# Order of work at eleven waits of TensorE in a float32 two-block transformer on one core

### Which function is being tuned?

```python
# layer 1: three branches (softmax attention "fox" and "mla", 8 heads each, and a scan "ssd", 16 heads)
hn = rms_norm(x, norm_mix_g);  u_mla, u_fox, u_ssm, u_gate = split(hn @ w_in)
y_a, y_b, y_c = mla(u_mla) @ w_br_mla, fox(u_fox) @ w_br_fox, ssm(u_ssm) @ w_br_ssm   # ssm ends in an rms_norm
g = sigmoid(u_gate + b_gate)
x = x + (g[0] * y_a + g[1] * y_b + g[2] * y_c) @ w_out
a = causal_dwconv(rms_norm(x, norm_ffn_g) @ w_up);  x = x + (silu(gate(a)) * val(a)) @ w_down
# layer a: a pooling mixer and 4 memory heads ("mema");  layer b: 12 stick-breaking heads ("sb"), 4 memory heads ("memb")
x = x + concat(mixer(rmsnorm(x)), softmax(q_mem @ mk.T) @ mv) @ w_out
x = x + (silu(gate(h)) * up(h)) @ w_down          # h = rmsnorm(x) @ w_gu
# stick-breaking: A[t,s] = sigmoid(z_ts) * prod over s < j < t of (1 - sigmoid(z_tj))
return rmsnorm(x, final_norm)
```

### Which lines change?

The list of steps changes in five places. In `ticks` (the heads mema, sb and memb) the turn C of the head before stands ahead of the values D of the pair before it. The norms m6 and m7 stand one head step later. Half of the second brs product stands ahead of the sum of the ssm norm. In layer b the fill of the head steps is dealt out anew: qq 1 and qq 2 are whole in one step, and three instead of two outb products are begun ahead. At the ffn1 and ffna norms the first half of the next weight split stands ahead of the last pair's high and low parts. Of the convolutional feed-forward's last two hidden chunks GpSimd does the first. At the end GpSimd does one of the four final multiplications, and the stores go in the order 0, 1, 3, 2. Seventeen instead of eleven warm-up matmuls run at the start.

```diff
--- before.py
+++ after.py
@@ -309,8 +309,8 @@
             out += starts(heads, t)
+            out += [("C", *heads[t - 1])] if 1 <= t <= n else []
             out += [("D", *heads[t - 2])] if t >= 2 and heads[t - 2][1] % 2 else []
-            out += [("C", *heads[t - 1])] if 1 <= t <= n else []
             out += [("B", *heads[t])] + ([("P", *heads[t])] if heads[t][0] in SOFTMAX else []) if t < n else []
@@ -347,7 +347,7 @@
             out += [("G", *heads[t + 1])] if t + 1 < n else []
-            out += {0: [("nm", "m6"), ("sq", "m7")], 1: [("nm", "m7")]}.get(t, [])
+            out += {1: [("nm", "m6"), ("sq", "m7")], 2: [("nm", "m7")]}.get(t, [])
             conv = [g for g in made if g[0] == "xbc"]
@@ -367,7 +367,7 @@
                       [("ssd", h) for h in range(SSM_H)])
-    st += [("g", "brs", 0), ("ns", "ssm", 3), ("nm", "ssm")] + [("g", "brs", n) for n in range(1, 4)]
+    st += [("g", "brs", 0), ("half", "brs", 1), ("ns", "ssm", 3), ("nm", "ssm")] + [("g", "brs", n) for n in range(1, 4)]
     st += late("ffn1", [("g", "out1", n) for n in range(4)]) + [("nm", "ffn1"), ("ffn", "1")]
@@ -386,10 +386,10 @@
-    more = [sum(both("kk", 1), []), *both("qq", 1), both("kv", 1)[0], both("kv", 1)[1] + both("kk", 2)[0],
-            both("kk", 2)[1] + both("qq", 2)[0], both("qq", 2)[1], *both("kv", 2), *both("qmb", 0)]
-    more += [[("ahead", i, m, 0)] for i in range(2) for m in range(2)]
-    more += [[("ahead", i, m, 4) for m in range(2)] for i in range(2)] + [[]]
+    more = [sum(both("kk", 1), []), sum(both("qq", 1), []), *both("kv", 1), *both("kk", 2), sum(both("qq", 2), []),
+            *both("kv", 2), *both("qmb", 0)]
+    more += [[("ahead", i, m, 0) for m in range(2)] for i in range(2)] + [[("ahead", 2, m, 0)] for m in range(2)]
+    more += [[("ahead", i, m, 4) for m in range(2)] for i in range(3)]
     heads = [("sb", h) for h in range(12)] + [("memb", h) for h in range(4)]
@@ -695,6 +695,7 @@
         tapped = sem("tapped")
+        pool_normed = sem("pool_normed")
         scaled, rest_copied = sem("scaled"), sem("rest_copied")
@@ -898,8 +899,8 @@
                         sp.dma_start(flat(mem2[:, :, :]), mem_d[:, :]).then_inc(mem2_here, 16)
-            for i in range(4):
-                sp.wait_ge(normed, NORMED["last"] + i + 1)
+            for n, i in enumerate((0, 1, 3, 2)):
+                sp.wait_ge(*((pool_normed, 1) if i == 2 else (normed, NORMED["last"] + n + 1)))
                 sp.dma_start(out[:, 2 * i * S:2 * (i + 1) * S], flat(x[:, 2 * i:2 * i + 2, :])).then_inc(stored, 16)
@@ -1147,7 +1148,7 @@
                 elif stage == "brs":
-                    last = feature3(stage, i, 256, two3, after("ssm") if i == 0 else None, (ssm_h, ssm_l))
+                    last = feature3(stage, i, 256, two3, after("ssm") if i == 0 else None, (ssm_h, ssm_l), half)
                 elif stage == "out1":
@@ -1400,7 +1401,7 @@
             pe.wait_ge(warm, 1)
-            for _ in range(11):
+            for _ in range(17):
                 mm(Ob[:, 0:P], pT[:, 0, 0:P], pT[:, 0, 0:P], start=True, stop=True)
@@ -1489,12 +1490,14 @@
-            def high(raw, q, wait_landed, wait_used=None):
+            def high(raw, q, wait_landed, wait_used=None, half=None):
...
                     act.wait_ge(*wait_used)
-                for a, e in halves_of(raw.shape[-1]):
+                for m, (a, e) in enumerate(halves_of(raw.shape[-1])):
+                    if half not in (None, m):
+                        continue
                     A(w_hi[:, q % 2, a:e], raw[:, a:e], ACT.Copy).then_inc(hi_ready, 1)
@@ -1503,13 +1506,13 @@
-            def splits(g, behind=None):
+            def splits(g, behind=None, half=None):
                 for key in split_at(g, behind):
...
                     high(ring[:, u % RING, 0:w[key[0]].shape[-1]], q, (landed[u % RING], 16 * (u // RING + 1)),
-                         used(BY_SPLIT[q - 2]) if q >= 2 else None)
+                         used(BY_SPLIT[q - 2]) if q >= 2 else None, half)
@@ -1619,6 +1622,12 @@
+            def split_behind(name, half):
+
+                for g, norm in LAST_PAIR.items():
+                    if norm == name:
+                        splits(g, True, half)
+
             def squares(name, i=None):
@@ -1626,6 +1635,8 @@
                     act.wait_ge(*wait)
+                if name in ("ffn1", "ffna") and i == 3:
+                    split_behind(name, 0)
                 if name in LATE and name not in ("x1", "ssm"):
@@ -1665,9 +1676,7 @@
                     n["wide"] += 1
-                    for g, norm in LAST_PAIR.items():
-                        if norm == name:
-                            splits(g, behind=True)
+                    split_behind(name, 1 if name in ("ffn1", "ffna") else None)
@@ -1931,14 +1940,17 @@
-            def low(raw, q, it, count):
+            def low(raw, q, it, count, half=None):
...
                 for m, (a, e) in enumerate(halves_of(raw.shape[-1])):
+                    if half not in (None, m):
+                        continue
                     dve.wait_ge(hi_ready, it * 2 * RING + (2 * count - 1 + m))
...
                         last.then_inc(head_low, 1)
-                last.then_inc(lo_ready, 1)
+                if half != 0:
+                    last.then_inc(lo_ready, 1)
@@ -1947,12 +1959,12 @@
-            def splits(g, behind=None):
+            def splits(g, behind=None, half=None):
                 for key in split_at(g, behind):
...
                         continue
-                    low(ring[:, u % RING, 0:w[key[0]].shape[-1]], q, 0, q + 1)
+                    low(ring[:, u % RING, 0:w[key[0]].shape[-1]], q, 0, q + 1, half)
@@ -2161,11 +2173,11 @@
-            def behind(name):
+            def behind(name, half):
...
                     if norm == name:
-                        splits(g, behind=True)
+                        splits(g, True, half)
@@ -2207,6 +2219,8 @@
                         dve.wait_ge(gained, i + 1)
+                        if i == 2:
+                            continue
                         V.tensor_tensor(x[:, 2 * i:2 * i + 2, :], x[:, 2 * i:2 * i + 2, :], factor(S), ALU.mult)\
@@ -2378,9 +2392,10 @@
                 if conv:
-                    dve.wait_ge(up_hid, NFF // RING * RING)
-                    for j in range(NFF // RING * RING, NFF):
-                        hidden(j, j % RING, j // RING)
+                    dve.wait_ge(hid_t, NFF - 1)
+                    dve.wait_ge(hid_high, NFF - 1)
+                    dve.wait_ge(up_hid, NFF - 1)
+                    hidden(NFF - 1, (NFF - 1) % RING, (NFF - 1) // RING)
@@ -2423,11 +2438,14 @@
                 elif s[0] == "sq" and len(s) == 3:
+                    early = s[1] in ("ffn1", "ffna")
+                    if early and s[2] == 3:
+                        behind(s[1], 0)
                     if s[1] not in ("x1", "ssm"):
...
                     if s[2] == 3:
-                        behind(s[1])
+                        behind(s[1], 1 if early else None)
                     if s[1:] == ("mixa", 3):
@@ -2506,6 +2524,11 @@
             for s in STEPS:
+                if s == ("nm", "last"):
+                    pool.wait_ge(gained, 3)
+                    pool.wait_ge(rstd_ready, len(NORM_AT))
+                    Q.tensor_tensor(x[:, 4:6, :], x[:, 4:6, :], rstd[:, 0:S].unsqueeze(1).to_broadcast([P, 2, S]), ALU.mult)\
+                        .then_inc(pool_normed, 1)
                 if s[0] == "G":
@@ -2513,6 +2536,7 @@
                             up(it * RING + u, u, it, base)
+                    up(NFF - 2, 0, NFF // RING, base)
```

### Where does the old version spend its time?

The page is one execution under the profiler, slowest core; times in us unless marked ns, Lnnn a source line. Parts: engine busy times, 40 slices in busy tenths (PEclk is TensorE's granted clock), DMA queues, the critical chain, the costliest instruction groups (busy, mean ns, idle before and its releaser), DMA issues.

```text
span 1105.9 us, 19448 instructions
## 1 busy us (share of the span) xinstructions
PE 1080.5 (98%) x7444; PEld 980.5 (89%) x7444; DVE 815.1 (74%) x1332; ACT 632.8 (57%) x1046; POOL 98.7 (9%) x112
## 2 busy tenths in 40 slices
PE   8999999999999999999999999999999999999997
PEld 8986999999999999988979888888899778888886
DVE  6856898668777999956765888876756447888654
ACT  6675767556657666644335655545567545555453
POOL 0000211056200333300000000000000000000000
PEclk9999999999999999999999999999999999999999
DMA  9345533455545556456426555445643036554451
GB/s 355 142 165 187 209 136 107 173 192 198 183 161 190 177 180 233 154 182 221 162 77 228 177 191 191 165 158 183 233 149 136 17 117 231 188 191 166 166 189 47
DMA packets 33899, 190.97 MB, mean 173 GB/s; under 512 B 3916, under 2 KB 7268, under 8 KB 16676
## 3 DMA queue, kind: packets, MB, share of 16 engines
q1 hardware_dynamic: 33252, 188.95, 48.4%
q10 hardware_dynamic: 576, 1.05, 0.3%
HBM read 187.86 MB, written 2.12 MB: 172 GB/s over the span
## 4 chain that ended last, share of the span: by engine, by line
PE 70%; DVE 16%; ACT 7%; issue 5%; DMA 1%; DVEq 1%; SPq 0%; ACTq 0%
PE bank L949 26%; PE bank L960 14%; PE bank L961 7%; DVE w_lo L1938 7%; DVE acc L2352 3%; PE S L960 3%; PE bank L1009 3%; ACT w_hi L1498 2%; PE O L960 2%; PE T L960 2%; PE S L961 2%; PE bank L1018 1%; PE O L1394 1%; PE O L961 1%; DVE pr L2332 1%
## 5 line engine op out<-in xcount | busy, mean ns | idle before, releaser
L1938 DVE TENSOR_TENSOR w_lo<-ring,w_hi 128x1024 fp32r<-128x1024 f32 (+2 forms) x354 | 379.3, 1113 | 97.9 <-ACT w_hi L1498 96.7
L1498 ACT ACTIVATE w_hi<-ring 128x1024 fp32r<-128x1024 f32 (+2 forms) x354 | 322.6, 961 | 192.7 <-PE bank L949 125.2
L949 PE MATMUL bank<-xhl,w_hi 128*128 128x256 f32 x1792 | 321.0, 282 | 1.9 <-DVE w_lo L1938 1.5
L949 PEld LDWEIGHTS bank<-xhl,w_hi 128*128 128x128 f32 x1792 | 273.4, 188 | 6.3 <-issue 4.9
L949 PE MATMUL bank<-xhl,w_lo 128*128 128x256 f32 x896 | 250.3, 279 | 0.0
L960 PE MATMUL bank<-hid,w_hi 128*128 128x512 f32 x528 | 184.9, 394 | 3.3 <-DVE w_lo L1938 2.9
L949 PEld LDWEIGHTS bank<-xhl,w_lo 128*128 128x128 f32 x896 | 168.8, 188 | 0.0
L961 PE MATMUL bank<-hid,w_lo 128*128 128x256 f32 x528 | 147.8, 280 | 0.0
L960 PE MATMUL bank<-xhl,w_hi 128*128 128x512 f32 x352 | 124.9, 392 | 1.3 <-DVE w_lo L1938 1.2
L960 PEld LDWEIGHTS bank<-hid,w_hi 128*128 128x128 f32 x528 | 99.2, 188 | 28.5 <-issue 6.0
L961 PE MATMUL bank<-xhl,w_lo 128*128 128x256 f32 x352 | 99.3, 282 | 0.0
(11 more groups left out here) (354 smaller groups left out, 1941.1 us busy)
## 6 DMA issues: line engine op xcount, KB each, us to landing
ring<-w_up SPq DMA_DIRECT2D x22, 1024.0 KB, 4.8
ring<-w_upa SPq DMA_DIRECT2D x22, 1024.0 KB, 4.8
ring<-w_upb SPq DMA_DIRECT2D x22, 1024.0 KB, 4.8
ring<-w_gate SPq DMA_DIRECT2D x12, 1024.0 KB, 4.9
ring<-w_down SPq DMA_DIRECT2D x16, 704.0 KB, 4.0
ring<-w_downa SPq DMA_DIRECT2D x16, 704.0 KB, 4.1
ring<-w_downb SPq DMA_DIRECT2D x16, 704.0 KB, 4.2
ring<-w_xbc SPq DMA_DIRECT2D x6, 1024.0 KB, 5.0
```

The lines of the kernel that those rows point to most:

```text
L949: last = mm(out, lhs, rhs, start=(start and k == 0 and (a, b) == (0, 0)), **kw, stop=(whole and k == ks[-1] and (a, b) == (1, 0)))
L1498: A(w_hi[:, q % 2, a:e], raw[:, a:e], ACT.Copy).then_inc(hi_ready, 1)
L1938: last = V.tensor_tensor(w_lo[:, q % 2, a:e], raw[:, a:e], w_hi[:, q % 2, a:e], ALU.subtract)
```

### What were the times without the change?

| what | value |
|---|---|
| time, median of 3 | 1108.15 us |
| the profiled execution's own time | 1107.72 us |
| its span in the trace | 1105.9 us |
| granted TensorE clock, mean | 0.997 |
| TensorE busy | 1080.5 us (98%) |
| VectorE busy | 815.1 us (74%) |
| ScalarE busy | 632.8 us (57%) |
| GpSimd busy | 98.7 us (9%) |
| chain that ended last | PE 70%, DVE 16%, ACT 7%, issue 5% |

### Did it help?

New time over old: 1.007, so slower.

The changed kernel takes 1115.79 us (median of 4 runs, 1115.27 to 1116.95) against 1108.18 us for the kernel before on the same chip: the ratio is 1.007 with a 95% interval of 1.0055 to 1.0086. It is slower, by 7.6 us.

What follows compares the result with a forecast made beforehand. TensorE was taken to bound the kernel, busy for 1080.5 of 1105.9 us, so only gaps could be won. 0.9 + 0.9 + 0.7 + 0.4 + 1.2 + 0.4 = 4.5, so 1108.15 - 4.5 = 1103.7 us, between 1101.2 and 1106.8.

Steps and rivals of the forecast that it cites:

- The norms m6 and m7: Norms' wait of 0.7 us for a score bank: 0.4 us won, since m7 meets new scores one step later.
- The turn ahead of the values: Values waiting 1.4 us for a stick head's weights come after a turn: 0.7 us won, as the turn may wait itself.
- the turns' own waits (1.8 us): TensorE's turns waiting for softmax weights, 1.8 us in all: left as they are.
- the strongest way to the other side: A turn ahead of the values leaves TensorE waiting for weights: ten pairs at 1.0 us would make it 1113.7 us.
- the slower side: Whole kernel slower by over 0.2%: chance 0.06.
- The layer b fill: Second pair of sb heads waits 0.9 us for the first; the whole qq product a step before covers it: 0.9 won.
- The seams: Wide products' waits for low parts, 4.1 us in all: 1.2 us won at the ffna and down1 seams.
- The ssm norm's sum: The 1.1 us wait for this sum gets half a brs product, longer than the wait, in front: 0.9 us won.
- The end: Final multiplications: one less on VectorE is 0.6 us, but GpSimd's own may end later, so 0.4 us won.
- The extra warm-up matmuls: First 15.4 us: the clock may rise from 0.89, but the first products wait for loads and splits, so 0 won.

### Why was the prediction wrong?

I forecast 4.5 us faster; the change is 7.6 us slower. The main cause of the measured outcome is the turn of one head ahead of the values of a pair: put alone into the kernel before, it costs 3.9 us (1111.86 against 1107.98 us), about half of the loss. Taken out of the changed kernel it gives as much back: the profiled execution falls from 1115.61 to 1111.7 us. The rest is three small parts that cost 2.8 us together (the norms m6 and m7, GpSimd's hidden chunk, GpSimd's multiplication at the end with the order of the stores), and the new fill of layer b, which makes the last feed-forward 2.6 us longer and, with the old order of a head step, the head steps 1.9 us shorter, a loss of 0.7.

**The turn ahead of the values.** I counted 0.7 us won, because the values that waited 1.4 us for a stick head would come after a turn, and left the turns' own waits (1.8 us) as they were. This is the step that failed, and the strongest way to the other side, ten pairs at 1.0 us, named its mechanism; I gave the slower side a chance of 6 in 100. Its price was wrong, though: 10.0 us for the turns, where 3.9 were lost. That its 1113.7 us lies near the measured 1115.79 is chance, since half of the loss has other causes. Here is the timeline of TensorE in the mema heads before the change, and then with the turn alone moved (start, us, engine, line, operation, out<-in, count; in brackets the idle time before and who ended it; L1367 is the turn, L1394 and L1397 are the values).

```profile
563.71 0.65 PE L1394 MATMUL O<-pT,mvv 128*64 128x256 f32 x4
564.19 0.60 PE L1397 MATMUL O<-pT,mvv 128*64 128x256 f32 x4
564.72 0.66 PE L1367 MATMUL T<-cst,pr 128*128 128x128 f32 x4
565.22 1.89 PE L930 MATMUL bank<-pooled,ring 128*128 128x256 f32 x8
568.15 0.66 PE L1367 MATMUL T<-cst,pr 128*128 128x128 f32 x4 [1.04 <-DVE pr L2289]
```

```profile
565.01 0.66 PE L1367 MATMUL T<-cst,pr 128*128 128x128 f32 x4 [0.94 <-DVE pr L2289]
565.60 0.65 PE L1394 MATMUL O<-pT,mvv 128*64 128x256 f32 x4
566.08 0.60 PE L1397 MATMUL O<-pT,mvv 128*64 128x256 f32 x4
566.61 1.99 PE L930 MATMUL bank<-pooled,ring 128*128 128x256 f32 x8
569.40 0.66 PE L1367 MATMUL T<-cst,pr 128*128 128x128 f32 x4 [0.79 <-DVE pr L2289]
```

Before, only the second turn waits, 1.04 us; ahead of the first stand the values, about 1.0 us of work that was long ready. With the turn moved, the first one waits 0.94 us with that work behind it, and the second still waits 0.79 us, although the values now stand ahead of it. The reason is that the loss is handed on, as ScalarE in the kernel with the turn alone moved shows:

```profile
566.71 0.60 ACT L1753 ACTIVATE pT<-T 128x512 f32<-128x512 f32 x1 [2.61 <-PE O L1397]
567.20 0.38 ACT L1768 ACTIVATE mixa<-O 128x256 f32<-128x256 f32 x1
567.47 0.48 ACT L1737 ACTIVATE pr<-S,st 128x256 f32<-128x256 f32 x1
```

ScalarE copies the turned head only when the values that used its buffer are done, so it sits idle for 2.61 us; the copy of the values and the exponential of the next head queue up behind, and the weights of the next turn come late with them. Before, the copy of the values was done by ScalarE first, at 564.87, and the exponential began at 566.23 instead of 567.47, of which 0.29 us is the later start of the stage. The stretch of the mema heads is 0.96 us longer. In the sb heads of the changed kernel it is the same: behind a half product as fill, the turn waited 0.92 and 1.53 us with values ready behind it.

**The layer b fill.** I counted 0.9 us won, because a whole product would cover the sb scores' wait for the pair before. That was right for the wait itself, which is gone. What I left out was the other end of the fill. With the order of the heads as before, the new fill makes head steps and outb 1.9 us shorter (100.56 against 102.46 us), but the last feed-forward (ffnb) 2.6 us longer (124.67 against 122.09), so 0.7 us are lost instead of 0.9 won. VectorE before the change, at the start of ffnb:

```profile
907.65 2.36 DVE L1938 TENSOR_TENSOR w_lo<-ring,w_hi 128x1024 fp32r<-128x1024 f32 x2
911.14 0.69 DVE L2137 SCALAR_TENSOR_TENSOR x<-bank,x 128x512 f32<-128x512 f32 x1 [1.14 <-PE bank L1009]
913.00 0.88 DVE L2160 SCALAR_TENSOR_TENSOR xhl<-x,par,xhl 128x256 fp32r<-128x256 f32 x2 [1.16 <-ACT xhl L1619]
```

VectorE after the change, and then TensorE:

```profile
911.18 2.36 DVE L1949 TENSOR_TENSOR w_lo<-ring,w_hi 128x1024 fp32r<-128x1024 f32 x2
...
916.87 2.36 DVE L1949 TENSOR_TENSOR w_lo<-ring,w_hi 128x1024 fp32r<-128x1024 f32 x2
919.14 0.68 DVE L2149 SCALAR_TENSOR_TENSOR x<-bank,x 128x512 f32<-128x512 f32 x1
920.99 0.88 DVE L2172 SCALAR_TENSOR_TENSOR xhl<-x,par,xhl 128x256 fp32r<-128x256 f32 x2 [1.16 <-ACT xhl L1622]
```

```profile
921.92 0.50 PE L961 MATMUL bank<-xhl,w_hi 128*128 128x512 f32 x1 [2.31 <-DVE xhl L2172]
```

Three products begun ahead are all unfinished until the last memory head, so their ring slots come free late: the first load of ffnb is issued at 905.12 us, 10.9 us ahead of ffnb's second matmul pair, where it was issued at 895.60 us, 16.0 us ahead, before the change. VectorE walks the list in order and has the second weight split ahead of the last outb evacuation. Before, the split was done at 910.0 and VectorE then waited 1.14 us for that product. Now the split starts at 916.87, and the evacuation, whose product was done at 915.4, comes at 919.14; TensorE waits 2.31 us for the low part. With the split moved behind the evacuation (and the old order of a head step) the stretch fell to 123.43 us: the first product no longer waits, but the second does, 1.24 us for the late split. The third product is not a loss by itself, though. With two begun ahead and the turn left as changed, ffnb took its 122.09 us again, but the head steps 3.4 us more, and the kernel 1116.31 us against 1115.79. Two begun ahead with the old order of a head step was not run.

**The norms m6 and m7.** I counted 0.4 us won and said that m7 would meet new scores one step later. It lost 1.2 us: the wait for a score bank is 1.02 us at head step 2 instead of 0.73 us at step 0, and a fox turn waits as well. Put back one step earlier, the stretch is 56.47 us again, 1.27 less. TensorE after the change:

```profile
123.80 1.10 PE L1281 MATMUL S<-sqr,cst 96*128 96x512 f32 x2 [1.02 <-DVE sc L2282]
...
145.84 0.55 PE L1368 MATMUL T<-cst,pr 128*128 128x128 f32 x3 [0.55 <-DVE pr L2303]
```

**The seams, counted at 1.2 us.** These are the waits of wide products for low parts at ffna and at layer 1's down product. At ffna the wait of 1.24 us for w_lo became one of 0.93 us for the low part of the last pair, and at ffn1 0.50 us became 0.83: with half the split ahead of that part, the part is late. The two stretches gain nothing. At the down product of layer 1 the change loses 0.6 us, and GpSimd is the cause. VectorE before (four taps of the convolution while GpSimd works, then the last four, while it is idle), then VectorE and GpSimd after:

```profile
461.77 2.83 DVE L2352 SCALAR_TENSOR_TENSOR acc<-pr,par,acc 128x255 f32<-128x255 f32 x4
...
466.73 1.78 DVE L2352 SCALAR_TENSOR_TENSOR acc<-pr,par,acc 128x255 f32<-128x255 f32 x4
```

```profile
468.39 2.77 DVE L2366 SCALAR_TENSOR_TENSOR acc<-pr,par,acc 128x255 f32<-128x255 f32 x4
471.83 0.43 DVE L2379 TENSOR_TENSOR sg<-sg,acc 128x256 f32<-128x256 f32 x1 [0.68 <-ACT sg L1827]
```

```profile
468.47 0.99 POOL L2520 TENSOR_TENSOR sg<-sg,acc 128x256 f32<-128x256 f32 x1 [2.49 <-ACT sg L1827]
469.53 0.47 POOL L2522 CAST hid<-sg 128x256 fp32r<-128x256 f32 x1
470.08 0.80 POOL L2524 TENSOR_TENSOR hid<-sg,hid 128x256 fp32r<-128x256 f32 x1
```

VectorE was to be relieved of one hidden chunk, 1.1 us of work. But while GpSimd does it, VectorE's taps take 2.77 instead of 1.78 us; ScalarE's step and the last chunk wait for them (0.68 us at 471.83), and TensorE waits 0.6 us for the chunk. The price stood in the trace of before: with GpSimd at work, at 461.77, four taps took 2.83 us. Both chunks back on VectorE return 0.59 us.

**The ssm norm's sum.** The wait of 1.1 us is covered, as I said, but in the brs products only 0.27 us is won of 0.9: the fourth one then waits 0.62 us for its low parts, which had been just in time. At ffn1 the 0.3 us are lost again.

**The end.** I counted 0.4 us won by a multiplication on GpSimd and said that its own may end later. The term was wrong in sign: 0.99 us lost. One line for the multiplications on VectorE before, and two after, VectorE and GpSimd (count: minimum, median and maximum in ns, first and last start in us):

```profile
L2210 DVE TENSOR_TENSOR x<-x,rstd x4: 685/686/692, 1100.2 to 1102.0; 128x512 f32<-128x512 f32 x4
```

```profile
L2224 DVE TENSOR_TENSOR x<-x,rstd x3: 679/693/1752, 1107.1 to 1109.4; 128x512 f32<-128x512 f32 x3
L2530 POOL TENSOR_TENSOR x<-x,rstd x1: 1703/1703/1703, 1107.2 to 1107.2; 128x512 f32<-128x512 f32 x1
```

Three multiplications on VectorE take 2.96 us where four took 2.50, for one of them takes 1752 ns: it starts at 1107.72 us, while GpSimd's own of 1703 ns runs (1107.22 to 1108.93), and ends 0.55 us behind it. The Trainium skill states the rule behind this, in "SBUF — State Buffer", section "SBUF: two separate sides": VectorE and GpSimd share one port pair, a VectorE operation with two inputs in SBUF competes for it with a GpSimd operation that reads SBUF, and the loser is blocked for the whole instruction. The trace agrees: once GpSimd was done, VectorE's multiplication took 0.55 us more, most of the 0.69 us that it takes alone. The 0.46 us of the multiplications are half of the loss. The other half is at the stores; here are their issues by SyncE, before and after:

```profile
1100.92 2.14 SPq L903 DMA_DIRECT2D out<-x  x4
```

```profile
1107.84 3.10 SPq L904 DMA_DIRECT2D out<-x  x4
```

The last store is issued by 1110.94 us, 0.86 us behind VectorE's last multiplication, instead of 0.36 us: GpSimd's part was done at 1108.93, but its store stands last in the order, behind the one that waits for VectorE. With all four on VectorE and the stores in order the end is 9.24 us long again.

**The extra warm-up matmuls.** I counted 0, and the stretch up to the first fox scores did not get shorter (107.92 against 107.67 us), although the granted clock rose from 0.89 to 1.00 in the first 15.4 us (below). No run had them alone.

### What carries over to other kernels?

In an engine's fixed order, ready work stands best in front of what still waits: a product that needs only old results is filler, and to move it behind a wait can cost twice, here and at the engine that clears its buffers. A wait that a new order covers is worth only what the next wait does not take back, so price the whole stretch by landmarks and ask of every product begun early which buffers it holds until it ends. Before work goes to an idle engine, look at what the busy engine does at that moment: here GpSimd's two helps relieved VectorE of 0.7 and 1.1 us and slowed it by 1.1 and 1.0.

### What did the runs show of the hardware?

Beside GpSimd's instructions VectorE's operations with two inputs took longer, in two places of one kernel: 1752 instead of 686 ns for a multiplication, 2.77 instead of 1.78 us for four taps.

The granted clock of TensorE was 0.56, mostly its level of 1.2 GHz, between 7.20 and 11.00 us before, after an idle time of 1.92 us behind the warm-up, and 1.00 with 17 warm-up matmuls. These are the windows of that stretch, before and then after (stretch, busy us and counts by engine, granted clock, DMA share, GB/s):

```profile
7.20:11.00 3.80, 3.62 (x16) 3.32 (x17) 2.54 (x6) 3.68 (x8) 0.00 (x0) 0.56 1.06 428
```

```profile
7.20:11.00 3.80, 2.59 (x22) 2.38 (x22) 2.27 (x5) 3.42 (x7) 0.00 (x0) 1.00 1.06 428
```

TensorE then does its products faster and waits more: 1.21 us at 10.24 us for the low part of a weight split, where it waited 0.18 before.

The granted clock also fell behind two short waits, in one execution. In the profiled execution of the kernel with the later split, TensorE waits 0.61 and 1.07 us at the start of layer 1's down products, with 0.6 us of work between, and from about 475.4 us on it runs at 1.2 GHz for some 3 us; that stretch takes 78.57 us instead of 77.05 with the same program there and nearly the same two waits (0.59 and 1.07 us) in the run with the old order of a head step alone put back, where the clock stayed at 1.00. Windows of TensorE in that kernel:

```profile
473.00:476.00 3.00, 1.93 (x8) 0.90 0.27 32
476.00:479.00 3.00, 3.00 (x12) 0.54 0.91 306
479.00:482.00 3.00, 3.00 (x19) 1.00 0.35 143
```

So these traces do not show that the waits bring the clock down, nor why it fell in one execution and not in the other.
